# The squared relu of an MLP: square from the relu's SBUF copy, high part written by ScalarE

## The diff under test

VectorE's product reads `ffr` twice instead of the accumulator and `ffr`. ScalarE writes the high part of `hid` as Square of `ffr` instead of a copy of `ffs`. The bank of PSUM is handed back after the relu. The next relu waits until the high part has been made from `ffr`, and GpSimd waits for both the high part and the product; each of these waits is a semaphore that existed before.

```diff
@@ the semaphore that frees a bank of acc @@
     elif _kind == FF1:
-        TAKEN.append(("ff1_evac", NG * FFG * _b + FFG * _x + _y + 1))
+        TAKEN.append(("ff1_relu", NG * FFG * _b + FFG * _x + _y + 1))
@@ ScalarE, hidden_high @@
-                e.wait_ge(S["ff1_evac"], f + 1)
-                e.activation(hidden(b, g)[:, 0, i, :], ffs[:, i % 2, :], ACT.Copy).then_inc(S["hid_hi"], 1)
+                e.wait_ge(S["ff1_relu"], f + 1)
+                e.activation(hidden(b, g)[:, 0, i, :], ffr[:, :], ACT.Square).then_inc(S["hid_hi"], 1)
@@ ScalarE, dense @@
                     e.wait_ge(S["ff1_evac"], f)
+                    e.wait_ge(S["hid_hi"], f)
                     e.activation(ffr[:, :], acc[:, GROUP_OF[g] % 2, :], ACT.Relu).then_inc(S["ff1_relu"], 1)
@@ VectorE, dense @@
-                    e.wait_ge(S["w_used"], 2 * g + 2)
                     if f >= 2:
                         e.wait_ge(S["hid_lo"], f - 1)
                     else:
                         e.wait_ge(KEPTOUT[f], 16 * (HEADS * UNIT // 2))
                     e.wait_ge(S["ff1_relu"], f + 1)
-                    e.scalar_tensor_tensor(out=ffs[:, y % 2, :], in0=acc[:, GROUP_OF[g] % 2, :], scalar=0.0, in1=ffr[:, :],
-                                           op0=ALU.max, op1=ALU.mult).then_inc(S["ff1_evac"], 1)
+                    e.tensor_tensor(ffs[:, y % 2, :], ffr[:, :], ffr[:, :], ALU.mult).then_inc(S["ff1_evac"], 1)
@@ GpSimd, hidden_low @@
                 e.wait_ge(S["hid_hi"], NG * FFG * b + FFG * g + i + 1)
+                e.wait_ge(S["ff1_evac"], NG * FFG * b + FFG * g + i + 1)
                 e.tensor_tensor(hidden(b, g)[:, 1, i, :], ffs[:, i % 2, :], hidden(b, g)[:, 0, i, :].bitcast(F32),
                                 ALU.subtract).then_inc(S["hid_lo"], 1)
```

## What the kernel has to compute

```python
h = modulate(rmsnorm(x, norm_mlp_w[l]), shift_m, scale_m)
x = x + gate_m[:, None, :] * (jnp.square(jax.nn.relu(h @ w_ff1[l])) @ w_ff2[l])
```

## Where the time went without the edit

| | |
|---|---|
| time, median of 3 runs | 2903.96 us (2897.76 to 2906.05) |
| the profiled execution, its own time | 2899.68 us |
| its span | 2897.9 us |
| TensorE matmul busy | 2816.1 us (97%) |
| VectorE busy | 1344.6 us (46%) |
| ScalarE busy | 1167.7 us (40%) |
| GpSimd busy | 1764.0 us (61%) |
| mean granted TensorE clock, share of full speed | 0.995 |

### One profiled run, no edit

The page is one execution under the profiler, slowest core; times in us unless marked ns, Lnnn a source line. Parts: engine busy times, 40 slices in busy tenths (PEclk is TensorE's granted clock), DMA queues, the critical chain, the costliest instruction groups (busy, mean ns, idle before and its releaser), DMA issues.

```text
span 2897.9 us, 38068 instructions
## 1 busy us (share of the span) xinstructions
PE 2816.1 (97%) x14376; PEld 2363.9 (82%) x14376; DVE 1344.6 (46%) x1880; ACT 1167.7 (40%) x2033; POOL 1764.0 (61%) x1331
## 2 busy tenths in 40 slices
PE   3899999999999999999999999999999999999998
PEld 2788888888888888888888888888888888888886
DVE  5656555454546546453535425544353443322133
ACT  2534343453334434353444434353333434443332
POOL 5656554676657756575656756666565657566553
PEclk9999999999999999999999999999999999999999
DMA  6334344432333323322232323423222224233342
GB/s 258 108 133 137 118 136 153 133 114 92 101 114 119 99 69 119 119 84 84 79 115 91 109 80 97 143 74 91 77 86 82 84 81 135 87 102 95 95 124 88
DMA packets 98102, 311.89 MB, mean 108 GB/s; under 512 B 11520, under 2 KB 11520, under 8 KB 95872
## 3 DMA queue, kind: packets, MB, share of 16 engines
q1 hardware_dynamic: 67248, 247.05, 27.4%
q10 hardware_dynamic: 30672, 62.40, 6.5%
HBM read 285.29 MB, written 24.12 MB: 107 GB/s over the span
## 4 chain that ended last, share of the span: by engine, by line
PE 88%; DVE 5%; POOL 2%; issue 2%; ACT 1%; DMA 1%; ACTq 0%; SPq 0%; POOLq 0%; DVEq 0%
PE acc L482 24%; PE acc L484 24%; PE acc L483 24%; PE pm L518 8%; PE pm L523 3%; DVE mixing L1197 1%; DMA x<-in_xT 1%; POOL w L1610 1%; POOL mT L1619 1%; POOL row L1692 1%; PE pm L614 1%; PE pm L532 1%; PE pm L619 0%; PE pm L645 0%; DMA raw<-in_w_all 0%
## 5 line engine op out<-in xcount | busy, mean ns | idle before, releaser
L1610 POOL TENSOR_TENSOR w<-raw,w 128x512 fp32r<-128x512 f32 x832 | 1130.1, 1361 | 957.6 <-ACT w L717 956.7
L717 ACT ACTIVATE w<-raw 128x512 fp32r<-128x512 f32 x832 | 521.6, 629 | 730.1 <-PE acc L484 673.3
L482 PE MATMUL acc<-mT,w 128*128 128x512 f32 x1536 | 626.6, 408 | 14.5 <-POOL w L1610 8.3
L484 PE MATMUL acc<-mT,w 128*128 128x512 f32 x1536 | 602.5, 392 | 0.0
L483 PE MATMUL acc<-mT,w 128*128 128x512 f32 x1536 | 600.4, 391 | 0.0
L482 PE MATMUL acc<-hid,w 128*128 128x512 f32 x864 | 352.6, 408 | 2.6 <-DVE ffs L1401 1.4
L482 PEld LDWEIGHTS acc<-mT,w 128*128 128x128 f32 x1536 | 290.3, 189 | 72.2 <-POOL w L1610 10.5
L484 PEld LDWEIGHTS acc<-mT,w 128*128 128x128 f32 x1536 | 289.3, 188 | 63.5
L484 PE MATMUL acc<-hid,w 128*128 128x512 f32 x864 | 338.6, 392 | 0.0
L483 PE MATMUL acc<-hid,w 128*128 128x512 f32 x864 | 337.7, 391 | 0.0
L483 PEld LDWEIGHTS acc<-mT,w 128*128 128x128 f32 x1536 | 290.8, 189 | 52.9 <-issue 1.0
(11 more groups left out here) (224 smaller groups left out, 3837.4 us busy)
## 6 DMA issues: line engine op xcount, KB each, us to landing
raw<-in_w_all SPq DMA_DIRECT2D x416, 512.0 KB, 3.6
ada_late<-in_ada_w SPq DMA_DIRECT2D x32, 512.0 KB, 5.0
xr<-in_xT ACTq DMA_DIRECT2D x48, 256.0 KB, 3.2
mixing<-in_ada_w SPq DMA_DIRECT2D x8, 1024.0 KB, 9.8
proj_kept<-ffs ACTq DMA_DIRECT2D x32, 256.0 KB, 2.3
out<-io ACTq DMA_DIRECT2D x32, 256.0 KB, 2.5
mixed_kept<-mixing ACTq DMA_DIRECT2D x28, 256.0 KB, 2.2
xr<-mixed_kept ACTq DMA_DIRECT2D x28, 256.0 KB, 2.7
```

The costliest lines, as they stand in the source:

```text
L482: e.matmul(bank, whi, x[:, 0, :], start=first, stop=False)
L484: m = e.matmul(bank, wlo, x[:, 0, :], start=False, stop=last)
L717: e.activation(w2[:, 0, local % HALVES, :], raw[:, tile % NRAW, local % 2 * NT:(local % 2 + 1) * NT], ACT.Copy).then_inc(S["w_hi"], 1)
L1610: e.tensor_tensor(w2[:, 1, local % HALVES, :], raw[:, tile % NRAW, local % 2 * NT:(local % 2 + 1) * NT], w2[:, 0, local % HALVES, :].bitca ...
```

## On the chip

Run time stayed within half a per cent, up by 0.22%.

The kernel with the change takes 2907.89 us (median of 18 runs, 2905.05 to 2914.32) against 2901.61 us for the kernel before (18 runs, 2897.76 to 2909.59). The ratio is 1.0022, with a 95% interval of 1.0015 to 1.0029: slower by 6.3 us, a small loss that is clear of the scatter.

What follows compares the result with a forecast made beforehand. The prediction took TensorE to set the time, busy for 2185.8 of 2200 us where the change acts. With 1.4 us won at most and a few microseconds either way, it forecast 2902 us, between 2894 and 2910.

Steps and rivals of the forecast that it cites:

- the bank of PSUM was not the limit: TensorE, 640 to 2840 us: its only wait for a bank freed by VectorE's product is 1.4 us, the most won.
- ScalarE's earlier high part is worth nothing: ScalarE: the high part no longer waits for VectorE, 0.68 us in the case shown, all of it ScalarE's idle time.
- the product gets longer: VectorE's product with two SBUF operands: 1.0 to 1.2 us instead of 691 ns, adding 40 to 65 us over 128.
- The 1196 ns: Time of a tensor_tensor of this shape with both operands in SBUF, against 683 ns with one in PSUM.
- VectorE's idle time swallows it: VectorE: the 40 to 65 us added fall on an engine with 336 us of idle time at this line alone.
- a few microseconds either way where the recurrence's VectorE steps shift: VectorE's recurrence steps, for which TensorE waits: shifts there move the time a few microseconds, faster or slower.
- The strongest way to slower: Slower products push back the recurrence's VectorE steps; waits on VectorE and GpSimd grow from 14 to 30 us, about 2920 us.
- The sum: Whole kernel: 1.4 us won at most, and a few microseconds either way from the recurrence's VectorE steps; 2902 us.

## Review

### Why the prediction was wrong

2902 us was forecast, between 2894 and 2910, with a chance of 0.83 that nothing over 0.3% would change. The measured 2907.89 us against 2901.61 us lies inside that range, but it is a loss clear of the scatter where none was forecast. The range was wide enough to hold it; the account behind it had one wrong step.

**The main cause.** The change is slower because VectorE's product now reads both its operands from SBUF. It is held up by GpSimd operations that are already running: 32 of the 128 products began beside one, and 23 of these took over 720 ns, up to 1784; before the change 26 began so, and none took over 694. A few of them stand ahead of the recurrence's steps on VectorE (`states` and `rvv`), for which TensorE waits: these waits grew from 4.7 to 9.7 us. With the product put back on the accumulator (and the bank of PSUM freed after it, as before), the kernel took 2900.76 us against 2902.74 us for the kernel before (ratio 0.9995); with the product in SBUF and ScalarE's part put back, it took 2907.68 us (ratio 1.0022), the same loss as the whole change at 1.0022. No run parts the product's place from the earlier bank. The cause rests on the trace there: before the change TensorE waited once for that bank, 1.4 us, and that wait went away.

The Trainium skill's page "SBUF — State Buffer", section "Who interferes with whom", says that a VectorE instruction with two SBUF inputs contends with a GpSimd instruction that reads SBUF, because its second input comes through the read interface that the two share. By that rule the product would be held up in the changed kernel and not before, and the runs agree: at most 695 ns with one operand in PSUM, and with two in SBUF up to 1784 ns in the change, 2537 ns with ScalarE's part put back, and 2534 ns for the old instruction with `ffr` in the accumulator's place.

**That the bank of PSUM was not the limit: right.** It was said that handing the bank back earlier saves 1.4 us at most. That one wait of TensorE went away; no run shows that anything else came of it.

**That ScalarE's earlier high part is worth nothing: right.** ScalarE's 41.7 us of waits for the product vanished. With that part of the change alone the ratio was 0.9995 (0.9986 to 1.0004).

**That the product gets longer: right in kind, too high in size.** It was put at 1.0 to 1.2 us in every tile, 40 to 65 us in all. It became 0.80 us in the mean, 14 us in all (102.4 against 88.4 us), because 105 of the 128 products were not held up and stayed under 720 ns. The 1196 ns from which the size was taken was itself a mean: those 24 instructions with both operands in SBUF took from 0.68 to 1.84 us, six of them under 0.70, so it was no price that every instruction pays.

**That VectorE's idle time swallows it: wrong, and this is the step that failed.** The prediction set the longer products against 336 us of idle time ahead of them and wrote "a few microseconds either way where the recurrence's VectorE steps shift". But idle time ahead of a product does not help the steps behind it. Near 1612 us in the kernel after, VectorE has no idle time from the product at 1602.76 us until the step for the states at 1613.67 us, and this run of steps is 1.53 us longer than before, 1.20 us of it in its two products. TensorE's wait for the states there went from 0.84 to 3.07 us. From the first relu to the last the waits for the states went from 3.7 to 6.7 us and those for `rvv` from 1.0 to 3.0 us: 5.0 us, less 1.4 us for the bank. (With the product put back, the `rvv` waits were still 1.6 us, so some 0.6 of the 5.0 us may not be the product's.) What a longer product does to these waits is to add to them, so the term had a sign: not "either way", but slower. The strongest way to slower that was named was this very mechanism, with waits that grow from 14 to 30 us and 2920 us; TensorE's idle time in fact grew from 14.2 to 18.6 us. The sum held the mechanism at nothing, and its few microseconds were taken for noise.

**What stood in no term: the clock.** Behind the wait of 3.07 us the granted clock was 0.50 of full speed for a while and 0.94 in the mean from 1600 to 1630 us, where the kernel before has 1.00; 6% of 30 us is 1.8 us. So a longer wait of TensorE cost more than itself. Of the 6.9 us by which the stretch from the first relu to the last grew in the profiled pair, 4.4 are idle time of TensorE and 2.5 are busy time, of which these 1.8 us are the larger part; the remaining 0.7 us were not traced.

**Where the loss sits: in part open.** The wait near 1612 us hangs on four products around it. With these four taken from PSUM and the other 124 from SBUF, that wait was 0.9 us, the clock there stayed at 1.00, and the ratio was 1.0003 (0.9993 to 1.0013), below the loss of the whole change. With only those four in SBUF the wait of 3.1 us was back, but the clock stayed at 1.00, and the ratio was 1.0005 (0.9996 to 1.0014). Neither time tells its kernel from the kernel before. How the microseconds divide is not shown: the stretch from the first relu to the last was 2.3 and 2.2 us longer than before instead of 6.9, each from one profiled execution, and in both the clock from 940 to 970 us, where none of these four products lies, was at 0.94 and not at 0.89 as in the kernel before, which is worth some 1.5 us; the kernels with the product or with ScalarE's part put back have 0.94 there too. With that added back they are 3.8 and 3.7 us, together 7.5, which is more than the 5.1 us that the whole change has without the 1.8 us of its clock. So these single executions do not divide the loss.

### What to carry to other kernels

Moving an operand from PSUM to SBUF did not make this VectorE instruction shorter (692 ns in the median either way), and it exposed it to a GpSimd operation already running; GpSimd was busy 61% of the time here, so the operand in PSUM was worth keeping. An engine that is half idle can still set the time: look for the steps that another engine waits for, and ask what is queued right ahead of them, not how much idle time the engine has in all. A mean over a group of instructions may mix short and long ones: look at the shortest and the longest before it is used as a price. Where TensorE was 97% busy and most of the change off its path, the little that was left had a sign, and it was worth giving that sign in the forecast even at 0.2%.

### What the runs showed of the hardware

- Reading the same tile twice from SBUF (`ffr` times `ffr`) is held up, as reading two different tiles is (`io` from `xr` and `row`: from 0.68 to 1.84 us in the kernel before): up to 1784 and 2537 ns as tensor_tensor in two kernels and 2534 ns as scalar_tensor_tensor, with medians of 692, 693 and 693 ns.
- ScalarE's Square of a 128x512 tile cost no more than its Copy: 623 ns against 634 ns in the median.
- A lower clock does not follow every wait of TensorE of some 3 us. After the 3.1 us for the states the granted clock from 1600 to 1630 us was 0.94 in the change, in the kernel with the high part put back and in that with the old instruction on SBUF operands, but 1.00 in the kernel with only four products from SBUF. What made the difference was not found.
